# Low parts on GpSimd and scaled queries on ScalarE in an input projection

## The diff under test

For every group but the first, VectorE makes the low parts of the first four chunks, and GpSimd those of the last four, counted by a semaphore of its own. The load of the next group waits for both. The scaled high part of the queries moves from VectorE to ScalarE, which makes it between its sums of squares (ahead of the first, fourth and seventh) and, for the last unit, behind the high parts of the K group.

```diff
     def load_group(self, sp, n):
-        sp.wait_ge(self.lo_ok, KD * n)
+        sp.wait_ge(self.lo_ok, KD + KH * (n - 1))
+        if n > 1:
+            sp.wait_ge(self.lo_pool, KH * (n - 1))
         load_in_group(sp, self.s["in_raw"], self.s["w_in"], IN_GROUPS[n], self.w_at[n])
...
     def split_low(self, dve, n):
         w = IN_WIDTH[n]
-        for c in range(KD):
+        for c in range(KH if n else KD):
...
+    def pool_low(self, pool, n):
+        w = IN_WIDTH[n]
+        for kk in range(KH):
+            pool.wait_ge(self.hi_ok, n * KD + KH + kk + 1)
+            pool.tensor_tensor(self.s["in_lo"][1][:, kk, 0:w], self.s["in_raw"][1][:, kk, 0:w], plain(self.s["in_hi"][1][:, kk, 0:w]), ALU.subtract).then_inc(self.lo_pool, 1)
+
+    def query_high(self, act, at):
+        sums = self.s["q_sum"][:, at % 2, :]
+        act.wait_ge(self.taken, FIRST_UNIT[G_Q] + at + 1)
+        for e in range(2):
+            for to in halves():
+                last = act.activation(self.s["q_hi"][to, 2 * at + e, :], sums[halves()[e], 0:P], ACT.Copy, scale=VD ** -0.5)
+        last.then_inc(self.query_hi, 1)
...
             if u == first:
-                pe.wait_ge(self.lo_ok, n * KD + c + 1)
+                if n and h:
+                    pe.wait_ge(self.lo_pool, (n - 1) * KH + kk + 1)
+                else:
+                    pe.wait_ge(self.lo_ok, KD + (n - 1) * KH + kk + 1 if n else c + 1)
...
         for t in range(TT):
+            if t % 3 == 0:
+                self.query_high(act, t // 3)
             act.wait_ge(self.squared, 2 + t)
...
         self.split_high(act, 4)
+        self.query_high(act, PAIRS - 1)
...
-            for e in range(2):
-                for to in halves():
-                    last = dve.tensor_scalar(s["q_hi"][to, 2 * at + e, :], made[halves()[e], 0:P], scale, None, ALU.mult)
-            last.then_inc(self.query_hi, 1)
-
...
     def pool(self, pool, free, count):
+        self.pool_low(pool, 1)
         pool.wait_ge(free, count)
         pool.memset(self.s["qbd"], 0.0).then_inc(self.zeroed, 1)
+        for n in range(2, NG):
+            self.pool_low(pool, n)
```

More of the change, by code:

```diff
@@ L1204, in __init__ @@
         self.w_at = [first_in] + [[k.sem(f"in_w_at{n}{h}") for h in range(2)] for n in range(1, NG)]
-        self.hi_ok, self.lo_ok, self.piece_used, self.made, self.taken = [k.sem(f"in_{n}") for n in ("hi_ok", "lo_ok", "piece_used", "made", "taken")]
+        self.hi_ok, self.lo_ok, self.lo_pool, self.piece_used, self.made, self.taken = [k.sem(f"in_{n}") for n in ("hi_ok", "lo_ok", "lo_pool", "piece_used", "made", "taken")]
         self.key_hi, self.query_hi, self.consts_in, self.zeroed = [k.sem(f"in_{n}") for n in ("key_hi", "query_hi", "consts_in", "zeroed")]
```

## The program it belongs to

```python
def _token_mix(u, q_pos, past, w_in, b_forget, g_q_latent, w_q_up, g_kv_latent, w_kv_up, w_out):
    proj = u @ w_in          # D_MODEL = 1024 rows
    sizes = (Q_LORA, KV_LORA, ROPE_DIM, FOX_W, FOX_W, FOX_W, FOX_HEADS)   # 384, 256, 32, 512, 512, 512, 8
    idx = np.cumsum(sizes)[:-1].tolist()
    c_q, c_kv, k_rope, f_q, f_k, f_v, f_gate = jnp.split(proj, idx, axis=-1)
    ...
    o_fox = _attend(f_q, fk_all, fv_all, q_pos, k_pos, True, lq, lk)      # scores scaled by head_dim ** -0.5
```

## Where the time went without the edit

| what | value |
|---|---|
| two timed runs | 1251.97 and 1367.96 us, median 1309.96 |
| profiled execution, its own time | 1247.1 us |
| its span on the slowest core | 1245.3 us (cores 1238.0 to 1245.3) |
| TensorE busy | 1172.3 us, 94% of the span |
| VectorE busy | 808.3 us, 65% |
| ScalarE busy | 529.7 us, 43% |
| GpSimd busy | 491.8 us, 39% |
| low parts of the projection, VectorE | 40 instructions, 738.8 to 854.9 us |
| GpSimd busy in 755 to 872 us | 0.21 us |

### One profiled run, no edit

The page is one execution under the profiler, slowest core; times in us unless marked ns, Lnnn a source line. Parts: engine busy times, 40 slices in busy tenths (PEclk is TensorE's granted clock), DMA queues, the critical chain, the costliest instruction groups (busy, mean ns, idle before and its releaser), DMA issues. The chain is left out here.

```text
span 1245.3 us, 20576 instructions; the slowest of 8 cores (1238.0 to 1245.3 us)
## 1 busy us (share of the span) xinstructions
PE 1172.3 (94%) x7852; PEld 1080.7 (87%) x7852; DVE 808.3 (65%) x1366; ACT 529.7 (43%) x996; POOL 491.8 (39%) x330
## 2 busy tenths in 40 slices
PE   3799999999999999998999799998998989999998
PEld 2699999999999998887887688898956877999998
DVE  4897676777677666545567967438346574477673
ACT  5733332323232323324445554225255672455653
POOL 2174545445353543534476530000032041447772
PEclk9999999999999999998999999999968996799999
DMA  7335464545555455888567632222020024579970
GB/s 210 88 109 174 141 189 137 157 140 178 161 162 149 141 170 142 238 211 235 188 179 215 205 93 94 60 69 83 1 72 2 13 85 136 150 205 241 262 260 20
DMA packets 166580, 179.54 MB, mean 144 GB/s; under 512 B 21154, under 2 KB 114674, under 8 KB 166226
## 3 DMA queue, kind: packets, MB, share of 16 engines
q1 hardware_dynamic: 166482, 178.22, 48.5%
HBM read 142.05 MB, written 36.13 MB: 143 GB/s over the span
## 5 line engine op out<-in xcount | busy, mean ns | idle before, releaser
L74 PE MATMUL ffn_bank<-x_hi,ffn_w_w_hi 128*128 128x256 f32 (+1 forms) x1232 | 350.6, 285 | 7.6 <-DVE x_lo L851 7.5
L75 PE MATMUL ffn_bank<-x_lo,ffn_w_w_hi 128*128 128x256 f32 (+1 forms) x1232 | 350.8, 285 | 0.0
L76 PE MATMUL ffn_bank<-x_hi,ffn_w_w_lo 128*128 128x256 f32 (+1 forms) x1232 | 349.2, 283 | 0.0
L74 PEld LDWEIGHTS ffn_bank<-x_hi,ffn_w_w_hi 128*128 128x128 f32 x1232 | 235.0, 191 | 8.7 <-DVE x_lo L851 8.7
L76 PEld LDWEIGHTS ffn_bank<-x_hi,ffn_w_w_lo 128*128 128x128 f32 x1232 | 235.3, 191 | 0.0
L75 PEld LDWEIGHTS ffn_bank<-x_lo,ffn_w_w_hi 128*128 128x128 f32 x1232 | 235.3, 191 | 0.0
L624 POOL TENSOR_TENSOR ffn_split_dn_lo<-ffn_in_dn_raw,ffn_split_dn_hi 128x512 fp32r<-128x512 f32 x88 | 131.3, 1499 | 113.0 <-ACT ffn_split_dn_hi L692 112.9
L603 POOL TENSOR_TENSOR ffn_w_w_lo<-gu_raw,ffn_w_w_hi 128x512 fp32r<-128x512 f32 x88 | 121.1, 1378 | 114.9 <-ACT ffn_w_w_hi L638 114.8
L603 POOL TENSOR_TENSOR ffn_w_w_lo<-ffn_w_s,ffn_w_w_hi 128x512 fp32r<-128x512 f32 x66 | 95.6, 1463 | 144.9 <-ACT ffn_w_w_hi L638 144.9
L74 PE MATMUL ffn_bank<-ffn_split_dn_hi,ffn_split_a_hi 128*128 128x512 f32 x308 | 122.6, 398 | 14.3 <-DVE ffn_split_a_lo L888 8.9
L76 PE MATMUL ffn_bank<-ffn_split_dn_hi,ffn_split_a_lo 128*128 128x512 f32 x308 | 121.3, 394 | 0.0
(11 more groups left out here) (451 smaller groups left out, 2592.5 us busy)
## 6 DMA issues: line engine op xcount, KB each, us to landing
gu_raw<-in_w_ffn_gu SPq DMA_DIRECT2D x44, 512.0 KB, 7.9
raw_a_raw<-in_w_ffn_gu SPq DMA_DIRECT2D x28, 512.0 KB, 8.3
ffn_w_w_raw<-in_w_ffn_down SPq DMA_DIRECT2D x11, 1024.0 KB, 5.5
a_rows<-ffn_w_a_st SPq DMA_DIRECT2D x22, 512.0 KB, 3.9
t_rows<-ffn_w_w_raw SPq DMA_DIRECT2D x44, 256.0 KB, 4.4
s_rows<-ffn_w_a_st SPq DMA_DIRECT2D x44, 256.0 KB, 3.3
ffn_in_dn_raw<-in_w_ffn_down SPq DMA_DIRECT2D x44, 256.0 KB, 4.0
ffn_in_dn_raw<-t_rows SPq DMA_DIRECT2D x44, 256.0 KB, 4.0
```

Of the source, the lines that this page charges most:

```text
L74: pe.matmul(out, w_hi, x_hi, start=first, stop=False)
L75: pe.matmul(out, w_hi, x_lo, start=False, stop=False)
L76: return pe.matmul(out, w_lo, x_hi, start=False, stop=last)
```

## Timing with the edit

The edit cost 0.55% of the run time.

| | before | after |
|---|---|---|
| median of all runs | 1255.05 us (42 runs) | 1259.21 us (43 runs) |
| ratio of the times | 1 | 1.0055, 95% interval 1.0029 to 1.0082 |
| span of the profiled execution | 1245.3 us | 1254.7 us |

The kernel became slower by about half a per cent: 0.0055 of about 1248 us is 6.9 us (3.6 to 10.2 us by the interval). The two medians take in every run, also such as the longer of the two timed at first, which the ratio leaves out; so their difference, 4.2 us, is less sure than the ratio.

The account below looks back on a forecast made before the run. The prediction took TensorE to bound this stretch, losing time only where a new weight group begins. Q +3, K +3 and latent keys +2 us made +8 us on about 1249.5 us: 1257 us, range 1247 to 1267 us.

Parts of the forecast that it names:

- The base: The kernel before was taken at about 1249.5 us, the middle between the profiled execution and the undisturbed timed run.
- The sum of +8 us on TensorE's path: Later low parts in Q, K and the latent keys were to add 8 us, all on TensorE's path.
- Q, forecast +3 us from GpSimd's end: Q group: GpSimd's four low parts end near 844.0 us against about 841.0, so the first unit ends some 3 us later.
- The latent keys, forecast +2 us: Latent keys' group: GpSimd's low parts take 3.5 us against 1.9; with the later load, about 2 us more.
- K, forecast +3 us: K group: load waits for GpSimd; its last four low parts take 6.0 us instead of 2.7, about 3 us more.
- TensorE's clock: TensorE in the changed stretch: the prediction gave no term for a change of its clock.
- The query latent's group: Query latent's weight group: it was said to have slack, and no loss was added for it.
- VectorE's relief: Ahead of K's low parts: VectorE's earlier readiness is worth nothing, since ScalarE waits for the load.
- The way to the other side: If K's load arrives early enough, VectorE's relief shortens the 4.13 us wait: about 1245 us; no chance of its own.

## Looking back

### Why the prediction named the cause and missed the size of the change

The main cause of the measured outcome: GpSimd's low parts, four in series behind the fifth high part, end later than VectorE's eight did, and TensorE's first Q and K units, and the load of the latent keys, wait for them. In the Q group the last low part came 7.98 us after the first high part began, against 5.57 us before (medians of the cores). With the low parts alone on GpSimd the kernel took 1.0058 times the time of before, as much as the whole change (1.0055); with the scaled queries alone on ScalarE it took 1.0005 times.

- **The base was mis-sized, and this is the step of the sum that failed.** The prediction put +8 us on 1249.5 us, the middle between one timed run and one profiled execution. The kernel before, timed 42 times, has a median of 1255.05 us, 5.5 us above that base. Against it, 1257 us is a step of only 2 us, where the ratio gives 0.55%, about 6.9 us. Two executions were too few to set a time against.
- **The sum of +8 us on TensorE's path** measured +8.0 us in the stretch, but not by the terms named. That the two agree is luck: Q and K were put 1.1 us too high together, and the latent keys 1.1 us too low.
- **Q, forecast +3 us from GpSimd's end:** measured +2.5 us. The mechanism is the one named; the price was a little high, since the forecast took 1.5 us for each low part from the feed-forward, and beside an almost idle VectorE GpSimd took 1.30 us (5.18 us for four).
- **The latent keys, forecast +2 us from slower low parts and a later load:** measured +3.1 us. With the first half of the weights loaded as soon as VectorE's low parts were made, the step went back to 7.43 us, that of before, with GpSimd's slower low parts still there. So the later load was needed for the whole of this loss.
- **K, forecast +3 us because its load goes out late and its last four low parts then take 6.0 us instead of 2.7:** measured +2.4 us. The price of the low parts was near, 5.26 us for GpSimd's four, but the load did not hold the group, and this is the step of the mechanism that failed. In the profile after, ScalarE began K's high parts at 859.12 us without any idle time, straight behind its sums of squares; with the first half of the weights loaded earlier the K step stayed at 65.0 us. Nor had the load been last before the change: VectorE began K's low parts 2.40 us after the first high part (850.71 against 848.31 us), and on five of the eight cores ScalarE began the high parts straight behind its sums of squares.
- **What held K in its place:** from VectorE's first reading of Q to K's last low part it took 13.9 us before, 14.9 us with the queries alone on ScalarE, and 17.9 us in the change (medians of the cores). So 0.9 us is ScalarE's longer queue less VectorE's relief. Of the other 3.1 us, 2.5 us is GpSimd's later end (8.0 us from the first high part to the last low part, against 5.6 us with the queries alone), and 0.6 us a later start of the high parts, behind the slower Q units. Of these 4.0 us the step shows 2.4, as before TensorE's first K unit ended 2.3 us behind the last low part, and in the change 0.65 us.
- **TensorE's clock, which the prediction put at nothing:** it fell to 0.50 behind the short waits of Q's first unit, and from VectorE's first reading of Q to Q's last product it took 7.9 us instead of 5.7 us. By the timelines about 0.6 of these 2.2 us reached K through ScalarE's queue, as above; the rest fell into time in which TensorE had to wait for K anyway. No run took the clock away alone.
- **The query latent's group, forecast to have slack:** it had; TensorE's instructions run through there without a wait.
- **VectorE's relief, said to be worth nothing for K:** with the queries alone moved it nearly paid for ScalarE's longer queue, +0.4 us in the K step; in the whole change it was lost behind GpSimd.
- **The way to the other side, 1245 us with the rest hidden:** it needed K's chain to end sooner, and K's last low part came 4.0 us later behind the first reading of Q.

### What to carry to other kernels

When a chain of pieces is split between two engines, compare when the last piece ends, not the two busy times: four pieces of 1.3 us that may begin only behind the fifth of eight high parts end later than eight of 0.61 us that begin behind the first. Where a buffer is shared between rounds, the last piece also decides when the next load goes out; let the half that is free be loaded by itself. Set a forecast of less than a per cent against a base from many runs, and state it as a difference.

### What the runs showed of the hardware that was not expected

**VectorE and GpSimd slow each other.** The timeline of after, VectorE in K's group while GpSimd makes its four low parts (861.89 to 867.15 us):

```profile
862.17 0.45 DVE L1379 TENSOR_REDUCE rows_q_sum<-ffn_bank 128x144 f32<-128x288 f32 x1
862.66 2.00 DVE L1387 TENSOR_SCALAR mid_qbd<-rows_q_sum 64x16 f32<-64x16 f32 x2
864.68 3.23 DVE L1391 SCALAR_TENSOR_TENSOR all_q_lo<-rows_q_sum,all_q_hi 64x128 fp32r<-64x128 f32 x4
```

The same two and four instructions took 0.35 and 1.19 us where GpSimd was idle; the reduction, which reads the product bank, was not slowed. The Trainium skill, "SBUF — State Buffer", section "Who interferes with whom", says that the two engines share a pair of ports, that an instruction of VectorE with two SBUF inputs contends with one of GpSimd that reads SBUF, that tensor_scalar can contend in its two-port modes, and that on trn2 a reduction never does; the trace agrees on who is slowed. The same section calls the shared pair an exclusive lock, and there the measurement decides: held in turn for whole instructions, a pair of low parts would take 0.69 + 1.30 = 1.99 us, and with the chunks alternated between the two engines it took 1.58 us. In the change itself this lies off the path, as VectorE then still waited 1.12 us for ScalarE's copy of K's first products; with the low parts alone on GpSimd it lay on it, where VectorE's four low parts of K took 5.62 us instead of 2.50.

**TensorE's clock fell after the short waits.** Windows of after, TensorE alone (window, length and busy time with instructions, granted clock, DMA share, GB/s):

```profile
842.00:844.00 2.00, 1.99 (x16) 1.00 0.00 0
844.00:846.00 2.00, 0.59 (x3) 1.00 0.01 4
846.00:848.00 2.00, 0.80 (x4) 1.00 0.00 0
848.00:850.00 2.00, 1.68 (x7) 0.56 0.00 0
850.00:852.00 2.00, 2.00 (x10) 0.50 0.29 74
852.00:854.00 2.00, 2.00 (x11) 0.50 0.98 341
854.00:856.00 2.00, 2.00 (x14) 0.73 1.00 373
```

Between 844 and 848 us TensorE was busy for 1.39 of 4 us, waiting for GpSimd at most 0.76 us at a time; then the granted clock fell to 0.50, the 1.2 GHz level, until about 855 us. In the stretch that answers to it, the 5.5 us from VectorE's first reading of Q, the granted clock was 1.00 on all eight cores before and with the queries alone on ScalarE; in the change it was 0.50 to 0.73, and with the low parts alone on GpSimd 0.50 to 0.75. From VectorE's first reading of Q to Q's last product it took 5.7 us before and with the queries alone, and 7.9 us in the change and 7.8 us with the low parts alone (medians of the cores). So the waits in Q's first unit also slowed the units behind it. What that cost K is read from timelines and was not tried by a run of its own: K's high parts began 9.9 us after the first reading of Q, against 9.3 us with the queries alone, so about 0.6 us.
